# Moving the sample-token window sums of a decoder trunk from VectorE to GpSimd

### What is the reference?

```python
def causal_depthwise_conv(u, prev, w, b):
    u_ext = jnp.concatenate([prev, u], axis=1)
    y = lax.conv_general_dilated(u_ext, w[:, None, :], (1,), 'VALID', feature_group_count=u.shape[-1], ...)
    return y + b, u_ext[:, u_ext.shape[1] - (width - 1):]

def mixer(l, x, prev_pool, prev_conv, prev_lru_conv, h0, start_pos):
    proj = x @ w_in[l]            # u_pool, u_val, u_glu, u_lru, u_gelu, u_gate
    y_a = pool_mixer(u_pool, ...) @ w_br_pool[l]         # trailing means over 2, 4, 8, 16 tokens, minus u
    glu = u_val * sigmoid(u_glu)
    c = causal_depthwise_conv(glu, prev_conv, conv_w[l], conv_b[l])           # width 31
    y_b = silu(layer_norm(c)) @ w_br_conv[l]
    xc = causal_depthwise_conv(u_lru, prev_lru_conv, lru_conv_w[l], lru_conv_b[l])  # width 4
    h = rg_lru(xc, h0, ...)
    y_c = (h * gelu(u_gelu)) @ w_br_lru[l]
    gates = sigmoid(u_gate + b_gate[l])
    return (gates[0] * y_a + gates[1] * y_b + gates[2] * y_c) @ w_out[l]

# per layer: x = LN(ALPHA*x + mixer(x)); x = LN(ALPHA*x + ffn(x)); ffn: dense in layer 0, top-2-of-8 experts in layer 1
```

### Which lines change?

The sample-token parts of the width-31 convolution, the width-4 convolution and the pooling means go from VectorE to GpSimd. There each channel tile is one product and a tree of halving additions (`halve`), with a scratch in `stat` instead of `zsq`. GpSimd's own 31 taps are now all behind the pooling windows. The scratch of those windows, `wsum`, lies where `gates` lies, so ScalarE's first gate sigmoid (stage 5) waits for them. The weight split that VectorE did in the middle of each merge (`between`) now stands ahead of the merge.

```diff
-        scratch = zsq[:, :, :].rearrange("p k t -> p (k t)")
...
-        wsum = scratch[:, wsum_at:wsum_at + 2 * (PW - 1 + TP)].rearrange("p (i t) -> p i t", i=2)
-        win_sum = scratch[:, 1600:1600 + C4 * NS_].rearrange("p (j b) -> p j b", j=C4)
+        wsum = carve([2, PW - 1 + TP], start=0)
+        prod = stat[:, 2, 0:NS_ * 32].rearrange("p (b k) -> p b k", b=NS_)
...
+            def halve(src, w):
+                while w > 1:
+                    w //= 2
+                    own.then(G.tensor_tensor(prod[:, :, 0:w], src[:, :, 0:w], src[:, :, w:2 * w], ALU.add))
+                    src = prod
+
+            def window_conv(win, taps, width, out, bias, done):
+                own.then(G.memset(prod[:, :, 31:32], 0.0))
+                for j in range(C4):
+                    w = taps(l, j, 0, width).unsqueeze(1).to_broadcast([P, NS_, width])
+                    own.then(G.tensor_tensor(prod[:, :, 0:width], win[:, l, j, :, :], w, ALU.mult))
+                    halve(prod, 32 if width > 16 else width)
+                    i = G.tensor_scalar(out[:, j, TP:T], prod[:, :, 0], 1.0, vec(bias, l, j), ALU.mult, ALU.add)
+                    i.then_inc(S[done], 1)
+                    pool.wait_ge(S[done], l * C4 + j + 1)
...
-                    G.tensor_tensor(pooled[:, j, 0:PW], o2, upool[:, j, PW - 1:2 * PW - 1],
+                    own.then(G.tensor_tensor(pooled[:, j, 0:PW], o2, upool[:, j, PW - 1:2 * PW - 1], ALU.subtract))
+                    halve(pool_s[:, l, j, :, PW - w:PW], w)
+                    own.then(G.tensor_scalar(prod[:, :, 1], prod[:, :, 0], 1.0 / w, None, ALU.mult))
+                    G.tensor_tensor(pooled[:, j, TP:T], prod[:, :, 1], pool_s[:, l, j, :, PW - 1],
                                     ALU.subtract).then_inc(S["pooled_ready"], 1)
...
-                conv_taps(0, TAPS_EARLY)
+                window_conv(win_s, conv_tap, CW, conv, "conv_b", "cw_ready")
...
+                window_conv(lru_s, lru_tap, LW, xc, "lru_conv_b", "xw_ready")
...
                 pool_windows()
-                conv_taps(TAPS_EARLY, CW)
+                for j in range(DT, C4):
+                    for k in range(CW):
...
+                            elif d == 0:
+                                act.wait_ge(S["pooled_ready"], (l + 1) * C4)
...
-                    if s != 1 and kind != "branch" and (s, l) != (15, 0):
+                    if s != 1 and (s, l) != (15, 0):
                         lo(b0 + 2 * s + 1 + AHEAD)
...
-                        window(win_s, conv_prod, conv_tap, CW, "conv_b", conv, "cw_ready")
-                        window(lru_s, lru_prod, lru_tap, LW, "lru_conv_b", xc, "xw_ready")
-                    if s == 4:
...
-                            own.did(V.tensor_reduce(win_sum[:, j, :], pool_s[:, l, j, :, PW - w:PW], X, ALU.add))
...
-                            V.scalar_tensor_tensor(pooled[:, j, TP:T], win_sum[:, j, :], 1.0 / w, pool_s[:, l, j, :, PW - 1],
-                                                   ALU.mult, ALU.subtract).then_inc(S["pw_ready"], 1)
...
-                        merge(s, None, between=b0 + 2 * s + 1 + AHEAD)
+                        merge(s, None)
...
-                        merge(s, "merge_done", between=b0 + 2 * s + 1 + AHEAD)
+                        merge(s, "merge_done")
...
-                        merge(s, "mg_ready", merged_lo, b0 + 2 * s + 1 + AHEAD)
+                        merge(s, "mg_ready", merged_lo)
```

More of the change, by code:

```diff
@@ L292, in trunk_kernel @@
         so_out = carve([DB])
-        scratch = zsq[:, :, :].rearrange("p k t -> p (k t)")
-        conv_prod = scratch[:, 0:C4 * NS_ * CW].rearrange("p (j b k) -> p j b k", j=C4, b=NS_)
-        lru_prod = scratch[:, 0:C4 * NS_ * LW].rearrange("p (j b k) -> p j b k", j=C4, b=NS_)
-        wsum_at = C4 * NS_ * CW
-        wsum = scratch[:, wsum_at:wsum_at + 2 * (PW - 1 + TP)].rearrange("p (i t) -> p i t", i=2)
-        win_sum = scratch[:, 1600:1600 + C4 * NS_].rearrange("p (j b) -> p j b", j=C4)
+        wsum = carve([2, PW - 1 + TP], start=0)
+        prod = stat[:, 2, 0:NS_ * 32].rearrange("p (b k) -> p b k", b=NS_)
         x_rows = carve([2, D], start=0)
@@ L334, in trunk_kernel @@
             x_hi x_split zeroed rows_zeroed dve gates_zeroed xc_ready xw_ready cw_ready cp_ready tanh_ready root_ready h_ready
-            hg_ready br_hi bp_hi br_ready pooled_ready pw_ready conv_done csq_done cv_ready silu_ready merge_done
+            hg_ready br_hi bp_hi br_ready pooled_ready conv_done csq_done cv_ready silu_ready merge_done
             mg_ready mg_hi mg_split packed zsq_ready m2_ready var_ready std_ready nz_ready norm_ready
@@ L498, in trunk_kernel @@
         DT = 3
-        TAPS_EARLY = 6
         GATHER_AT = VISIT - 2
@@ L665, in _ @@
                 pool_windows()
-                conv_taps(TAPS_EARLY, CW)
+                for j in range(DT, C4):
+                    for k in range(CW):
+                        src, w = glu[:, j, k:k + TP], conv_tap(l, j, k)
+                        if k == 0:
+                            own.then(G.tensor_scalar(conv[:, j, 0:TP], src, w, vec("conv_b", l, j), ALU.mult, ALU.add))
+                        else:
+                            tap = stat[:, k % 2, 0:TP]
+                            own.then(G.tensor_scalar(tap, src, w, None, ALU.mult))
+                            i = G.tensor_tensor(conv[:, j, 0:TP], tap, conv[:, j, 0:TP], ALU.add)
+                            if k < CW - 1:
+                                own.then(i)
+                            else:
+                                i.then_inc(S["cp_ready"], 1)
                 pool.wait_ge(S["h_ready"], l + 1)
@@ L843, in _ @@
                                 pe.wait_ge(S["xc_ready"], l * C4 + j + 1)
-                                pe.wait_ge(S["xw_ready"], l + 1)
+                                pe.wait_ge(S["xw_ready"], l * C4 + j + 1)
                                 empty(pe, (nm, l, j))
@@ L850, in _ @@
                                 pe.wait_ge(S["pooled_ready"], l * C4 + j + 1)
-                                pe.wait_ge(S["pw_ready"], l * C4 + j + 1)
                                 empty(pe, ("pm", l, j))
@@ L1249, in _ @@
                         act.wait_ge(S["cp_ready"], (l + 1) * (C4 - DT))
-                        act.wait_ge(S["cw_ready"], l + 1)
+                        act.wait_ge(S["cw_ready"], (l + 1) * C4)
                         fn(conv_sq, conv, ACT.Square).then_inc(S["csq_done"], 1)
@@ L1594, in conv_taps, with merge @@
                                 tap_at[j] = own.did(i)
[L1596 to L1606, removed]
+                def merge(s, done, then=None):
                     for d in range(KT):
-                        if d == 4 and between is not None:
-                            lo(between)
                         name = ("mix", l, s, d)
@@ L1642, in _ @@
                 for s, what in enumerate(IN_ORDER):
-                    kind = what[0]
                     lo(b0 + 2 * s + AHEAD)
-                    if s != 1 and kind != "branch" and (s, l) != (15, 0):
+                    if s != 1 and (s, l) != (15, 0):
                         lo(b0 + 2 * s + 1 + AHEAD)
@@ L1684, in _ @@
                                     tap_at[j] = own.did(i)
-                        window(win_s, conv_prod, conv_tap, CW, "conv_b", conv, "cw_ready")
-                        window(lru_s, lru_prod, lru_tap, LW, "lru_conv_b", xc, "xw_ready")
-                    if s == 4:
[L1689 to L1692, removed]
-                            own.did(V.tensor_reduce(win_sum[:, j, :], pool_s[:, l, j, :, PW - w:PW], X, ALU.add))
-                        own.after(own.n)
-                        for j, w in enumerate(WINDOWS):
-                            V.scalar_tensor_tensor(pooled[:, j, TP:T], win_sum[:, j, :], 1.0 / w, pool_s[:, l, j, :, PW - 1],
-                                                   ALU.mult, ALU.subtract).then_inc(S["pw_ready"], 1)
                     if s not in (6, 10):
@@ L1711, in _ @@
                         dve.wait_ge(S["xc_ready"], (l + 1) * C4)
-                        dve.wait_ge(S["xw_ready"], l + 1)
+                        dve.wait_ge(S["xw_ready"], (l + 1) * C4)
                         own.did(V.tensor_tensor(ig, ig, xc, ALU.mult))
```

### What does the profiler show before the change?

One profiled execution on the slowest core, in us unless ns is written; L12 is line 12 of the kernel. 1 busy time (PEld: TensorE's weight loads), 2 busy tenths in 40 slices (PEclk: granted clock), 3 DMA queues, 4 the chain that ended last, 5 costly groups with the idle time before them and its releaser, 6 DMA issues.

```text
span 1609.1 us, 40982 instructions
## 1 busy us (share of the span) xinstructions
PE 1428.6 (89%) x17645; PEld 1173.4 (73%) x17645; DVE 1391.7 (86%) x1443; ACT 1056.8 (66%) x971; POOL 261.4 (16%) x289
## 2 busy tenths in 40 slices
PE   6987898999899689689999999899898897987886
PEld 4875787888788578488698698777775765765653
DVE  4899977545589997779989999999999999999994
ACT  3682464435457436467777787877877877778773
POOL 2499411000058951100000000000000000000000
PEclk9997999999999899799999999999999998999997
DMA  9634554546563545259999999999999999999980
GB/s 302 236 135 169 171 172 157 169 159 229 178 221 106 178 139 199 91 212 361 402 370 376 401 393 400 408 408 399 408 398 403 404 397 408 401 402 409 399 333 27
DMA packets 155265, 463.81 MB, mean 288 GB/s; under 512 B 8063, under 2 KB 10239, under 8 KB 155053
## 3 DMA queue, kind: packets, MB, share of 16 engines
q1 hardware_dynamic: 152572, 455.38, 75.2%
q0 software_dynamic: 1760, 4.50, 1.0%
q10 hardware_dynamic: 752, 1.32, 0.2%
HBM read 459.74 MB, written 2.89 MB: 288 GB/s over the span
## 4 chain that ended last, share of the span: by engine, by line
PE 35%; DVE 33%; DMA 14%; issue 12%; ACT 5%; SPq 1%; DVEq 0%; ACTq 0%
DVE w_lo L1972 12%; PE ps L703 11%; PE ps L705 11%; PE ps L704 11%; DVE arena L1589 6%; DMA stage<-in_moe_w_gate 5%; DVE w_lo L1474 5%; DMA stage<-in_moe_w_up 5%; ACT w_hi L1421 3%; DMA stage<-in_moe_w_down 2%; DMA stage<-in_w_in 2%; DVE z L1959 1%; ACT w_hi L1138 1%; DVE arena L1985 1%; DVE arena L2003 1%
## 5 line engine op out<-in xcount | busy, mean ns | idle before, releaser
L1972 DVE SCALAR_TENSOR_TENSOR w_lo<-stage,w_hi 128x2048 f16<-128x2048 f32 x330 | 743.1, 2284 | 46.1 <-ACT w_hi L1421 45.2
L1421 ACT ACTIVATE w_hi<-stage 128x2048 f16<-128x2048 f32 x330 | 628.0, 1909 | 180.0 <-PE ps L705 68.2
L703 PE MATMUL ps<-arena,w_hi 128*128 128x128 f16 (+7 forms) x3952 | 581.2, 216 | 78.3 <-DVE arena L1705 30.3
L704 PE MATMUL ps<-arena,w_hi 128*128 128x128 f16 (+7 forms) x3952 | 581.2, 216 | 7.7 <-issue 7.5
L705 PE MATMUL ps<-arena,w_lo 128*128 128x128 f16 (+7 forms) x3952 | 581.1, 216 | 7.4 <-issue 7.4
L703 PEld LDWEIGHTS ps<-arena,w_hi 128*128 128x128 f16 x3952 | 392.9, 101 | 92.6 <-issue 63.7
L704 PEld LDWEIGHTS ps<-arena,w_hi 128*128 128x128 f16 x3952 | 393.2, 101 | 18.0 <-issue 9.9
L705 PEld LDWEIGHTS ps<-arena,w_lo 128*128 128x128 f16 x3952 | 393.4, 101 | 15.1 <-issue 8.9
L703 PE MATMUL ps<-xh,w_hi 128*128 128x264 f16 x1184 | 332.7, 281 | 26.7 <-issue 11.5
L1474 DVE SCALAR_TENSOR_TENSOR w_lo<-stage,w_hi 128x2048 f16<-128x2048 f32 (+1 forms) x106 | 241.3, 2296 | 105.5 <-ACT w_hi L1138 105.3
L704 PE MATMUL ps<-xl,w_hi 128*128 128x264 f16 x1184 | 332.5, 281 | 0.0
(11 more groups left out here) (298 smaller groups left out, 1087.6 us busy)
## 6 DMA issues: line engine op xcount, KB each, us to landing
stage<-in_moe_w_gate SPq DMA_DIRECT2D x112, 1024.0 KB, 9.8
stage<-in_moe_w_up SPq DMA_DIRECT2D x112, 1024.0 KB, 9.9
stage<-in_moe_w_down SPq DMA_DIRECT2D x112, 1024.0 KB, 10.1
stage<-in_w_in SPq DMA_DIRECT2D x44, 1024.0 KB, 5.9
stage<-in_ffn_w_gate SPq DMA_DIRECT2D x10, 1024.0 KB, 5.2
stage<-in_ffn_w_up SPq DMA_DIRECT2D x10, 1024.0 KB, 5.1
stage<-in_ffn_w_down SPq DMA_DIRECT2D x10, 1024.0 KB, 5.3
stage<-in_w_out SPq DMA_DIRECT2D x8, 1024.0 KB, 5.5
```

Of the source, the lines that this page charges most:

```text
L703: mm(out, ah, bh, start=start, stop=False, skip_group_check=True)
L704: mm(out, ah, bl, start=False, stop=False, skip_group_check=True)
L1421: fn(w_hi[:, n % SLOTS, :], stage[:, n % SLOTS, :], ACT.Copy, scale=WS).then_inc(S["hi_done"], 1)
L1972: V.scalar_tensor_tensor(w_lo[:, n % SLOTS, :], stage[:, n % SLOTS, :], WS, w_hi[:, n % SLOTS, :], ALU.mult, ALU.subtract).then_inc(S["lo_ ...
```

### How long did it take before?

| what | value |
|---|---|
| time, median of 3 runs | 1610.89 us (1609.67 to 1611.28) |
| profiled execution: time, span | 1611.28 us, 1609.1 us |
| TensorE busy | 1428.6 us (89%) |
| VectorE busy | 1391.7 us (86%), 1443 instructions |
| ScalarE busy | 1056.8 us (66%) |
| GpSimd busy | 261.4 us (16%), 289 instructions |
| chain that ended last | PE 35%, DVE 33%, DMA 14%, issue 12%, ACT 5% |
| DMA | 463.81 MB, mean 288 GB/s |

### What was expected?

The prediction took GpSimd's later end, past VectorE's, to bound the square in both mixer layers: 5 + 11 = 16 us slower, 1626 us, range 1608 to 1640.

### Faster or slower?

The edit cost 1.4% of the run time.

The kernel after takes 1632.26 us (median, 1630.92 to 1633.98) against 1610.28 us before (1608.58 to 1611.28): 22.0 us slower, ratio 1.0138 with a 95% interval of 1.0120 to 1.0155.

What follows compares the result with a forecast made beforehand.

Steps and rivals of the forecast that it cites:

- VectorE's saving: Window arithmetic taken off VectorE's chain in the mixer layers: 3.8 and 1.15 us, about 5 us a layer, 10 in all.
- GpSimd's end: GpSimd's conv taps ahead of the square: end near 198 us in layer 0, about 610 in layer 1.
- 18 pooling instructions: Pooling windows on GpSimd, layer 0: 18 x 0.45 = 8 us come behind the conv and LRU windows.
- six more taps behind the windows: GpSimd's conv taps, layer 0: six more late ones at 2.8 us each, 17 us.
- The conv and LRU windows: On GpSimd in layer 0: they fit where the six early taps and a wait were.
- the gate sigmoid's new wait: ScalarE's gate sigmoid waiting for GpSimd's pooling windows: counted as absorbed by slack.
- to wait at the square for GpSimd: At the conv output's square: GpSimd ends 5 us after the old square in layer 0, 11 in layer 1; VectorE's gain becomes waiting.
- The weight split ahead of each merge: VectorE's weight split, now ahead of each merge: counted as absorbed by slack.
- GpSimd's price: The 64 added GpSimd instructions a layer: estimated 0.45 us each with hand-off and stalls, 29 us a layer.

### Why was the prediction right in direction and time, and wrong in one step?

**The main cause.** The sample-token sums, 64 instructions a layer on GpSimd, make GpSimd's pooling windows and conv taps end too late, and ScalarE, TensorE and VectorE wait for them. With all of the change except the move of the sums, the kernel took 1611.34 us, the same as before (ratio 1.0008, 0.9998 to 1.0018); with the sums moved as well it took 1632.26 us. In layer 0 GpSimd's taps ended at 174.4 us before, at 189.3 with the new order alone, still 3.9 us ahead of the square of the conv output, and at 198.6 with the sums. The new order had used 14.9 of GpSimd's 18.6 us of slack there; the sums without it were not tried. VectorE's saving, 5 us a layer on the chain before, went into waits and into slower taps.

**Right: GpSimd's end.** The prediction priced GpSimd's later end by 18 pooling instructions of 0.45 us and six more taps behind the windows, and put it near 198 us in layer 0 (its terms, 174.4 + 8 + 17, add up to 199.4) and 610 us in layer 1. It ended at 198.6 us, and in layer 1 at 620.4 us, which is 612.7 once the 7.7 us by which GpSimd began that layer later (474.23 us instead of 466.51) are taken off. The pooling instructions cost 7.4 us, as priced. But the total of layer 0 hid two errors that cancelled, and that is luck. The conv and LRU windows were said to fit where six taps and a wait had been; they ran over by 7.6 us (the copy behind them came at 85.66 us instead of 78.02), their 46 instructions taking 0.63 us each on average with the hand-offs, and not 0.45. And 31 late taps took 79.8 us against 70.7 for 25, which is 9 us more and not 17, since a tap took 2.6 us on average instead of 2.8.

**Right in part: the time.** Forecast were 1626 us and 16 us slower, measured 1632.26 us and 22. In the trace the square of the conv output moved by 7.1 us in layer 0 (forecast 5) and by a further 14.3 us up to that of layer 1 (forecast 11); the rest of the span behind it took 1008.0 us against 1009.7. That a sum over GpSimd's end alone came so near is in part luck, as VectorE ended just as late.

**Wrong: the gate sigmoid's new wait was counted as absorbed by slack.** ScalarE waited 14.9 and 9.4 us there for the pooling windows, and VectorE then 15.5 and 11.7 us for the weight pieces that ScalarE did late. The prediction had taken VectorE to end early and to wait at the square for GpSimd. In fact VectorE's last taps ended at 200.1 us, 1.5 us behind GpSimd's, and VectorE was the square's last releaser in both layers. The step that failed is the look at only one way from the windows to the square. ScalarE did its work in the order of its program: with the sigmoid held to 118.78 us, the weight pieces written behind it came at 124.95 and 127.02 us, and VectorE needed those.

**Left out: VectorE's taps beside GpSimd's.** The saving was counted as if VectorE's other work kept its length. Its last twelve taps took 4.82 us in each layer before, when GpSimd's taps had ended, and 6.83 and 7.51 us beside them; the fifteen taps ahead of those took 9.41 us in layer 0 instead of 7.32, and in layer 1 the same 9.4 us as before, where GpSimd's taps had run beside them too. This is read from rows that coincide: in every run with the sums moved GpSimd's taps ran to the end, so no run takes this part alone.

**Which of the two ways costs the time: both.** With the gate wait alone taken away (the pooling windows' scratch in another buffer) the kernel took 1641.64 us, 9.4 more than with it, GpSimd's taps now releasing the square. With GpSimd's last 19 taps alone not awaited it took 1628.94 us, hardly different from the kernel with the change (ratios to before 1.0114, 1.0097 to 1.0131, and 1.0138, 1.0120 to 1.0155). With neither it took 1617.30 us. No run divides what was left above the kernel before, 7.6 us. The trace shows three things there: a third way in layer 0, TensorE's pooling matmul, which stood 9.8 us waiting for the same windows; in layer 1 a wait of VectorE for a weight piece, of 7.8 us, behind the LRU windows; and VectorE's last twelve taps at 7.5 us in each layer, as GpSimd's taps still ran.

**The weight split ahead of each merge** was counted as absorbed, and that held: it is part of the kernel that took 1611.34 us.

**Why GpSimd's price was high.** Some groups of its window instructions after the change, the costliest first (xcount | busy us, mean ns):

```profile
L605 POOL TENSOR_SCALAR arena<-stat,par 128x8 f32<-128x8 f32 x16 | 19.7, 1232 | 1.7
...
L595 POOL TENSOR_TENSOR stat<-stat 128x16 f32<-128x16 f32 x20 | 7.2, 360 | 1.6
...
L595 POOL TENSOR_TENSOR stat<-stat 128x8 f32<-128x8 f32 x22 | 6.3, 284 | 1.7
```

A sum of 8 columns took 0.28 us on average and one of 16 took 0.36, so half the columns saved a fifth of the time, and the tree of halvings pays more by the instruction than by the element. VectorE's version did the width-31 windows of all four channel tiles in three instructions, 2.6 us on the chain of layer 0 (78.12 to 80.71 us); GpSimd's took 29, and 16.6 us, from 55.98 to 72.6 us. And the bias addition of 8 columns (first row) took 0.28 us at best and 5.09 at worst. Its long ones, like GpSimd's long taps, coincide with VectorE's weight splits, which the next rows show for a tap (VectorE's timeline, then GpSimd's):

```profile
153.39 5.01 DVE L1489 SCALAR_TENSOR_TENSOR w_lo<-stage,w_hi 128x2048 f16<-128x2048 f32 x2
```

```profile
154.15 4.96 POOL L675 TENSOR_SCALAR stat<-arena,par 128x256 f32<-128x256 f32 x1
...
160.03 0.97 POOL L675 TENSOR_SCALAR stat<-arena,par 128x256 f32<-128x256 f32 x1
```

The same instruction takes 0.97 us when no split runs. The Trainium skill, page "SBUF — State Buffer", section "Who interferes with whom", says that a VectorE instruction with two SBUF inputs contends with a GpSimd instruction that reads SBUF, that the ports they share are an exclusive lock, and that the order of issue decides which of the two blocks. The trace agrees: the split reads two SBUF tensors and started first, and the tap took 4.96 us beside a pair of splits that last 5.01.

### What carries over to other kernels?

Before work goes to an engine that looks idle, take its end in that stage and every wait on what it makes, not its share of the span: GpSimd was 16% busy over the span and full for 66.5 of 71 us where it mattered. Follow each wait through the in-order program of the engine that waits, since the delayed instructions behind it may feed the very engine that was to be relieved. And when two chains end together, taking one away proves little; take away each, and both.

### What did the runs show that was not expected?

Taking a wait away made the kernel slower: 1641.64 us without the gate wait against 1632.26 with it. While VectorE stood in that wait, GpSimd's taps ran unstalled (0.92 and 0.72 us for the two halves of a tap at 119.5 us and behind); without it the windows ended 4 us later in layer 0 and the taps of layer 1 took 3.7 us longer. That VectorE's splits did this is read from rows that coincide, and was not isolated in a run. And TensorE, idle for 7.0 and 12.9 us ahead of its float32 matmuls behind the square, ran the first of them at a granted clock of 0.50 (the lower level, 1.2 GHz): 647 ns each instead of 386, which cost 2.55 us in layer 0 and 2.74 in layer 1.
